# The planner's queue model and number of passes in an eight-core hybrid decoder block

## What was changed

In the planner's forward pass two assumptions change. An issue on SyncE used to take 0.1 us whatever the queue held; it now takes 0.35 us, and SyncE is taken as held until 2.0 us before the transfer starts, so that a plan with a full queue has SyncE standing still and choosing its next transfer only afterwards. A conversion (`cv`) used to put 0.45 times 13.0, that is 5.85 us, on the modelled transfer queue; it now puts 8.5 us. The backward pass is as it was. The main part is planned with twelve backward and forward passes instead of four, and the order with the shortest modelled end is kept. The planner class is that of the front part too (`P.run()`, no backward pass), so the first assumption also bears on the order there. No instruction, tile or wait rule is edited otherwise.

```diff
@@ forward
             if eng == "SP":
                 s = max(t + 0.1, dma)
                 dma = s + dur
                 self.fin[step] = dma + 1.8
-                free[eng] = t + 0.1
+                free[eng] = max(t + 0.35, s - 2.0)
             else:
                 self.fin[step] = t + dur
                 free[eng] = t + dur
                 if step[0] == "cv":
-                    dma = max(dma, t) + 0.45 * self.info[step][6]
+                    dma = max(dma, t) + 8.5
@@ make_plan
-    return P.run(4)
+    return P.run(12)
```

## The computation

```python
def reference(x, ...):
    h = _rms(x, norm1_g)
    u, q, k, v, qi, ki, wi, gates = split(h @ w_in)
    y_ssm = s5_branch(u, ...)                  # state-space scan, gelu, GLU
    # sparse attention: index scores, the top 256 keys of each query, softmax over these
    iscore = sum_h relu(qi . ki) * wi          # masked to the past
    idx    = top_k(iscore, 256)
    y_att  = softmax(q . k[idx]) @ v[idx]
    merged = sigmoid(g_ssm) * (y_ssm @ w_proj_ssm) + sigmoid(g_att) * (y_att @ w_proj_attn)
    x = x + merged @ w_out
    h2 = _rms(x, norm2_g)
    return x + (silu(h2 @ w_ffn_gate) * (h2 @ w_ffn_up)) @ w_ffn_down
# D_MODEL 1024, SEQ 2048, 8 heads of 64, 4 index heads of 64, D_FF 2816
```

## Where the time went without the edit

| | before |
|---|---|
| time, median of 3 (lowest, highest) | 1374.46 us (1374.26, 1383.32) |
| profiled execution: time, span of the slowest core | 1377.64 us, 1376.1 us |
| spans of the 8 cores | 1360.1 to 1376.1 us |
| busy: PE, DVE, ACT, POOL | 1096.4 (80%), 904.1 (66%), 815.2 (59%), 393.6 us (29%) |
| mean granted TensorE clock of the slowest core | 0.888 |
| chain that ended last | PE 51%, DVE 14%, issue 10%, DMA 8%, ACT 7%, POOL 6%, SPq 3% |
| transfers | 182.58 MB, mean 133 GB/s |

### Its profile

How to read it: one execution, slowest core, us unless ns; L and a number is a source line. 1 busy time by engine, 2 the same in 40 slices (tenths; PEclk the granted TensorE clock), 3 DMA queues, 4 the chain that set the end, 5 groups by cost and what they waited for, 6 DMA issues and landing times.

```text
span 1376.1 us, 24287 instructions; the slowest of 8 cores (1360.1 to 1376.1 us)
## 1 busy us (share of the span) xinstructions
PE 1096.4 (80%) x6632; PEld 517.2 (38%) x6632; DVE 904.1 (66%) x1423; ACT 815.2 (59%) x1372; POOL 393.6 (29%) x1140
## 2 busy tenths in 40 slices
PE   0798834277776769698989799987879899997999
PEld 0345412133322224243334444443444345443444
DVE  5799827853765779887887699888677951223111
ACT  4666443355765678768878977786887554114110
POOL 0001003542364744535455233344311100110000
PEclk9999966556877879899879899999989999998999
DMA  6969742668697769533344143447622433462431
GB/s 149 248 135 120 90 78 58 106 77 126 99 161 171 155 138 194 129 118 126 122 139 165 66 134 127 141 142 212 213 96 96 153 126 121 149 214 93 152 109 58
DMA packets 56243, 182.58 MB, mean 133 GB/s; under 512 B 10080, under 2 KB 25312, under 8 KB 45536
## 3 DMA queue, kind: packets, MB, share of 16 engines
q1 hardware_dynamic: 45744, 151.15, 35.3%
q0 software_dynamic: 8736, 29.24, 17.6%
q10 hardware_dynamic: 1632, 0.65, 0.2%
HBM read 188.49 MB, written 42.99 MB: 168 GB/s over the span
## 4 chain that ended last, share of the span: by engine, by line
PE 51%; DVE 14%; issue 10%; DMA 8%; ACT 7%; POOL 6%; SPq 3%; DVEq 0%; POOLq 0%; ACTq 0%
PE psall L1620 18%; PE psall L1634 10%; PE psall L1589 8%; PE psall L1600 4%; ACT arena L1672 2%; DMA arena<-qi_scratch 2%; DMA arena<-arena 2%; PE psall L1497 2%; PE psall L1493 2%; PE psall L1511 2%; SPq L1331 2%; DVE arena L1893 2%; DVE arena L1159 1%; DVE arena L1156 1%; DVE arena L1157 1%
## 5 line engine op out<-in xcount | busy, mean ns | idle before, releaser
L1893 DVE TENSOR_SCALAR_CACHE_REDUCE arena<-arena 128x384 uint8<-128x384 f32 (+6 forms) x224 | 313.5, 1407 | 84.9 <-POOL arena L2070 78.2
L1672 ACT ACTIVATE arena<-arena 128x768 uint8<-128x768 f32 (+6 forms) x224 | 303.9, 1357 | 102.3 <-POOL arena L2070 91.8
L1620 PE MATMUL psall<-arena 128*128 128x512 bf16 x1408 | 326.6, 389 | 9.8 <-ACT arena L1748 6.1
L1620 PEld LDWEIGHTS psall<-arena 128*128 128x128 bf16 x1408 | 138.4, 100 | 181.3 <-issue 30.0
L1589 PE MATMUL psall<-arena 128*128 128x512 bf16 x768 | 189.8, 402 | 19.6 <-DVE arena L1954 11.5
L1634 PE MATMUL psall<-arena 128*128 128x512 bf16 x704 | 164.5, 387 | 2.8 <-DVE arena L1989 2.8
L2068 POOL TENSOR_SCALAR arena<-arena 128x2 int32<-128x2 f32 x210 | 59.7, 284 | 279.2 <-ACT arena L1672 141.5
L1589 PEld LDWEIGHTS psall<-arena 128*128 128x128 bf16 x768 | 75.9, 102 | 119.1 <-issue 45.8
L1989 DVE TENSOR_TENSOR arena<-arena,psall 128x512 bf16<-128x512 f32 x88 | 60.3, 686 | 78.3 <-PE psall L1620 63.6
L1689 ACT ACTIVATE arena<-psall 128x512 bf16<-128x512 f32 x136 | 80.9, 595 | 37.3 <-PE psall L1497 36.2
L1634 PEld LDWEIGHTS psall<-arena 128*128 128x128 bf16 x704 | 68.3, 99 | 86.1 <-issue 12.0
(11 more groups left out here) (248 smaller groups left out, 1650.6 us busy)
## 6 DMA issues: line engine op xcount, KB each, us to landing
arena<-wgu_scratch SPq DMA_DIRECT2D x44, 1024.0 KB, 5.6
arena<-wm_scratch SPq DMA_DIRECT2D x32, 768.0 KB, 7.7
arena<-x SPq DMA_DIRECT2D x32, 512.0 KB, 7.3
arena<-wd_scratch SPq DMA_DIRECT2D x16, 1024.0 KB, 5.5
arena<-wo_scratch SPq DMA_DIRECT2D x8, 1024.0 KB, 5.5
y<-arena SPq DMA_DIRECT2D x32, 256.0 KB, 2.2
arena<-wd_scratch SPq DMA_DIRECT2D x8, 768.0 KB, 5.2
wgu_scratch<-w_ffn_gate POOLq DMA_DIRECT2D x5, 1024.0 KB, 15.1
```

The lines of the kernel that those rows point to most:

```text
L1620: i = e.matmul(bank(st), lhsT=w[:, kc, :], rhs=XB[:, kc, :], start=(kc == 0), stop=(kc == 7))
L1672: e.activation(out=jk[:, 0:width(qt)], in_=isc[qt], func=AF.Sign, bias=bias, accum_out=CNT[:, k, 1:2]).then_inc(ca.sem, ca.up((k, j)))
L1893: e.tensor_scalar(out=jk[:, 0:width(qt)], in0=isc[qt], scalar1=thr, scalar2=float(KSEL - width(PAIR[k][1])), op0=ALU.is_ge, op1=ALU.add, a ...
```

## Expected

The prediction took TensorE to bound the kernel late, but not during weight conversion, where its chain passes through three transfers. It summed 1374.5 - 18 (transfer order) - 3 (passes) = about 1353 us, range 1320 to 1388 us.

## Measured

New time over old: 1.0147, so slower.

The changed kernel takes 1400.89 us (median of 6 runs) where the kernel before took 1378.02 us beside it. The ratio is 1.0147, with a 95% interval of 1.0117 to 1.0178: it is slower by 1.5%. One of the six executions of each kernel was in a slower state of the chip (1483.59 and 1431.1 us); the medians count it and the ratio leaves it out, so the medians alone divide to 1.0166. The forecast was 1353 us, faster.

The account below looks back on a forecast made before the run.

Parts of the forecast that it names:

- A more truthful charge for conversions gives a better plan: In the plan, converted weights are expected later, nearer to the 14 us conversions take to land; no separate size in the sum.
- the way to the other side: First dense block ordered later, strands overlap less, dense end grows 15 to 20 us: about 1392 us; slower by over 1%, 0.16.
- Holding SyncE orders the small urgent transfers better: While weights convert, ready small transfers go ahead of bulk loads; two could shrink from 57.6 to some 10 us.
- The 33.5 us that TensorE idles from 330 to 424 us are what can be gained: While weights convert, TensorE's idle 33.5 of 94 us is the upper bound on the gain there; 18 to 20 us taken.
- One sum for two assumptions: Whole plan: SyncE's hold and later converted weights together save 18 us, extra passes 3 us, from 1374.5 us.
- Eight more passes are worth a few microseconds at most: Planner's passes: more can only shorten the modelled end, worth a few microseconds either way; 3 us in the sum.

## Review

### Why the prediction was wrong

**The measured cause.** The change made the kernel 1.5% slower (1400.89 against 1378.02 us) because the plan, charging 8.5 us of the transfer queue for each weight conversion while it also holds SyncE behind a full queue, believed that the loads of the first dense block would land late (its first gate weights at 283.3 us of planned time instead of 227.5). It therefore saw no hurry in that block's merge part and put VectorE's drains of it, the steps that read TensorE's products and free their banks, behind more steps of the threshold search: 97 counting steps instead of 67 ahead of the last drain, with a hole of 19.4 us for TensorE in the plan itself, by the planner run alone. On the chip TensorE then waited 40.7 us for these drains between 400 and 600 us, where it had waited 7.7 us, 23.0 us of it in one piece, and the first gate product began at 556.3 us instead of 503.0. With 15 of the main part's 18 conversions cut to 32 KB each in both orders, the new one was still 27.9 us slower, with the same hole of 23.0 us: the order of instructions costs this, not the conversions' traffic. That the drains carry all of it, and not in part the loads that the same order issues later, is not shown, since no run moved the drains alone.

**A more truthful charge for conversions gives a better plan: wrong, and this is the step that failed.** The prediction took the longer charge as bringing the plan nearer to the 14 us that conversions take to land, gave it no cost in its sum, and named the harm by it only as the way to the other side. With the charge alone the kernel took 1389.66 us (ratio 1.0079). With SyncE held in the plan, charges of 3.0, 5.85, 8.5 and 10.0 us gave ratios of 0.9882, 0.9919, 1.0147 and 1.0350. At 3.0 us, against some 8.3 us of the engines' time for each megabyte converted (an estimate from the queue's 17.6% of 1376.1 us for 29.24 MB before), TensorE waited for no weights from 400 to 600 us, where the first gate weights are used, and the kernel took 1363.97 us, the least of these four, though its interval overlaps that of 5.85 us. The planner puts conversions and SyncE's loads in one line, one after another. The Trainium skill's page "DMA: Bandwidth & Descriptors", section "Queues, rings and completion order", states that each engine alternates between the queues that have work, packet by packet; a load need not then stand behind a whole conversion. No run here separates the two queues' packets, but the order planned at 3.0 us, which ran without a wait for weights, is in line with it.

**Holding SyncE orders the small urgent transfers better: right in direction, too large in size.** Alone it took the kernel to 1369.32 us, ratio 0.9919, about 11 us where 18 were counted. Loads of merge weights landed in 9.3 us instead of 23.9, but the 64 KB loads of index queries in 14.2 instead of 15.6. A transfer that is chosen ahead of bulk loads need not land much sooner while conversions keep the engines busy. Even with most of the conversions' bytes taken away the old order gained only 1.3%, some 17 us.

**The 33.5 us that TensorE idles from 330 to 424 us are what can be gained: not found there.** In the same 94 us TensorE is busy for 55.4 us after, and for 57.0 with the hold alone, which is faster, against 60.5 before; with the charge alone, which is slower, it is busy for 69.2. So what TensorE does in this stretch does not tell the time of the kernel. Taking most of the conversions' bytes away gave back 11.3 us of the idle time there (71.8 us busy), less than the 18 that the prediction asked of a new order. The gain of the hold alone shows later: its first gate product is no earlier (509.7 us), but its last attention product begins at 1164.8 instead of 1175.9 us.

**One sum for two assumptions: they do not add up.** The prediction weighed the hold and the charge as one better model. The charge alone costs 0.8% and the hold alone gains 0.8%, and yet both together cost 1.5%. The planned start of the first gate product moves by 20.8 us with the charge, by 7.0 with the hold, and by 45.5 with both: that SyncE, held in the plan behind conversions, delays every load after them is the likely reason, and it is argued from the planner's code.

**Eight more passes are worth a few microseconds at most, with 3 us in the sum: the bound is right, the 3 us are nothing.** With these assumptions the twelve passes keep the order that four would, on all five engines.

**The way to the other side.** The prediction named one, with a chance of 0.16: the first dense block ordered later, and a dense end, where VectorE and ScalarE have little to do, that grows by 15 to 20 us. Its first half is what happened, and it was given too small a chance. Its second half is not: from the start of the last attention product to the end the kernel took 191.2 us after and 200.2 before. What grew is the stretch between the last index-score product and the last attention product, from 265.0 to 308.9 us, in which TensorE had the dense work to do that it had missed (busy for 280.89 us of it against 240.46). The first block ended 62 us later (736.4 against 674.6 us), and the kernel only some 23: in the lost stretch the search runs on, and its last score product stands at 903.5 us instead of 910.9. A block that falls behind is caught up in part.

### What to carry to other kernels

In a kernel whose order is planned ahead, an assumed duration is not a measurement to be made true but a weight in a choice: ask what the plan will do while it believes itself waiting. An expected wait that does not come leaves in-order engines busy with the filler that was put ahead of urgent drains, and the engine with the most work starves behind them. Test a new figure for the model alone, and over a range, before taking it in. Here the plans pointed the right way before any run: the modelled ends of all six (1101.7, 1107.3, 1116.4, 1125.6, 1131.4, 1153.4 us) stand in the order of the measured times (1363.97, 1369.32, 1378.02, 1389.66, 1400.89, 1426.74 us), although each is reckoned by its own assumptions and a longer charge lengthens it by itself. Look for holes of the busiest engine in the plan, too: the hole of 23.0 us on the chip stood there with 19.4.

### What was unexpected of the hardware

TensorE's granted clock follows the holes. In the 23 us in which TensorE did nothing (490.9 to 513.9 us after) it was 0.59 of full speed, and right after them four matmuls took 1.87 us (0.47 each) where twelve had taken 2.75 us (0.23 each) right before; from 400 to 600 us the mean was 0.76 after and 0.85 before, between the two levels of 1.2 and 2.4 GHz; in the two kernels' window from 600 to 1100 us it is 0.94 in both. Much less traffic barely moved it: the new order with most of the conversions' bytes taken away had 0.77.

Cutting the conversions' queue from 29.24 to 15.57 MB gave the old order only 17 us, although the queue's share of the engines' span fell from 17.6% (242 us of 1376.1) to 8.5% (115 us of 1354.7).
